# One free list of steps in place of a periodic schedule, in a fused decoder layer

## The diff under test

`FIRST`, `SCHED` and `LAST` go; `ORDER` is one list of 910 letters (350 f, 256 x, 264 y, 40 z), as many of each as before. Each stream's own steps keep their order, and no step's instructions are altered; what differs is where the steps of one stream stand among those of the others, and the periods are no longer alike. In the old list the first x ends at place 80 and the first y begins at place 82; in the new one at 78 and 83. Later streams begin within three places of where they began (x of chunk 1 eight places sooner).

```diff
-SCHED = ("z y f y f y f z z y y z y z y f y x f f x y y x f x x f f x f x f f x x y f x f f f y f f f x x x f "
-         "x f x f y x f x y f x y f x y x f x f y x y f f y x f f f f f y x f f x f y f y f x y f f x f y x f "
-         "x y f f y f y y f x x y x y y y f f y f").split()
-FIRST = ("f f f f x f f f x x f x x f x f x f f x f x f x f f f f f x f f x f x f x x f x f x f x f f f x f f "
-         "f f f x f f x f x f x f f f x f x f x f x x f f x f x f f x x f").split()
-LAST = ("z y y z z y y z y z y y y x x x x x y x x y x x y y x y y y x x x x x y x y x y x y x y x y x y x y "
...
+ORDER = ("""
+f f f f x f f x x f x x f f x f f x f x f f x x f f f x x f x f f f x f f f x f x x f f x f x f x f f x f f x f x f f
+f x x f f f f x f f x f x f f x f x x x f f f f y y y x f y x y y f y y f x f f f y y x x f f x f x f f x x f x f y y
+f f f f f x x x f x f x y x f x f y f f y x y x f x y x f y x f f y f f f f f x y x x f y f f f y f x y f f y f f x f
+x y f y x f y f y x x y f f y x f y y y z y f f y z z y f y z y z f y x y y f x f x y x y f x f x f x f f f x x y x y
...
+""").split()
...
-        for s in FIRST + [s for s in SCHED if s != "z"] + 5 * SCHED + LAST:
+        for s in ORDER:
             assert next(live[s], "end") != "end", s
             each()
```

More of the change, by code:

```diff
@@ L37 @@
 NV = _o
-SCHED = ("z y f y f y f z z y y z y z y f y x f f x y y x f x x f f x f x f f x x y f x f f f y f f f x x x f "
-         "x f x f y x f x y f x y f x y x f x f y x y f f y x f f f f f y x f f x f y f y f x y f f x f y x f "
-         "x y f f y f y y f x x y x y y y f f y f").split()
-FIRST = ("f f f f x f f f x x f x x f x f x f f x f x f x f f f f f x f f x f x f x x f x f x f x f f f x f f "
-         "f f f x f f x f x f x f f f x f x f x f x x f f x f x f f x x f").split()
-LAST = ("z y y z z y y z y z y y y x x x x x y x x y x x y y x y y y x x x x x y x y x y x y x y x y x y x y "
-        "x y x y y x x x y x x y x x y y x y y y z y y y y y y y y z y y y y y y y y y z y y y y y y y z y y "
-        "y y y y y y y z z z z z z").split()
+ORDER = ("""
@@ new lines @@
+f f f f x f f x x f x x f f x f f x f x f f x x f f f x x f x f f f x f f f x f x x f f x f x f x f f x f f x f x f f
+f x x f f f f x f f x f x f f x f x x x f f f f y y y x f y x y y f y y f x f f f y y x x f f x f x f f x x f x f y y
+f f f f f x x x f x f x y x f x f y f f y x y x f x y x f y x f f y f f f f f x y x x f y f f f y f x y f f y f f x f
+x y f y x f y f y x x y f f y x f y y y z y f f y z z y f y z y z f y x y y f x f x f y x y x f x f x f f f x x y x y
+f f f x f f x x x f f f x f y x f x f x f y x y x f f f x y y y x f f x y f f f f f x y f y f x f y f y x f y f f x f
@@ new lines @@
+f f y f y f y x f x x x y y y x y f y f y f z f y y f y z z y y y z y z f x y f f f f x y y x x f f f x f x x f x x x
+y f f y f x f x x f f f x x y x f y x f y x f f x f y x f f y f x y f x f y f x f f f y f f y x f f y f y x f y f f x
+f x f y x f f x y y y f x y x f y x y f f y y f f z y y f y z z y f y z y z x y y f f f f x y y x x f f x f x x f f x
+f f x x f y f y f f f x y f x f f x f x f x y x x f y x x y x x f f y y f f y x f f f f f f y x f y x y f f x f x y f
+f x y f f y f f x x y x y f y x f y x y y y f f f y z y f y f y z z y y f z f y z x y y f x x f f y x x y x x f f y f
@@ new lines @@
+f f x x x y f f x f x f f f f x x f f x f y x x f y f f x y f x y x f y f x y f y x f f f x f f f f y x y f x y f x f
+y f f x f f y f x y f x x y y f f y y x y x y f f y y f z y f y f y z y y z y f z z x y f y f x f y y f x x x f x f x
+f f f x x x y f f f f x f f y f x x f f x f x y x f f y x f y x x y x f x y f x y x f y f y f f f f f x f f x f y f y
+f y f f y x x f f f y y f x f y x f y x x y x y y y f f y z y y z y y z y z z y f x y y x x x x y x x y x x y y x y y
+x x y x x x y x y x y x y x y x y x y x y x y x x y x x y y x x x x y y y x y y y z y y y y y y y y y y y y z y y z y
@@ L51 @@
+y y y y y y y y y y y y y z y y y y z y z z z z z
+""").split()
 class Arena:
```

## What the kernel has to compute

```python
def reference(x, mem, ...):
    h = layer_norm(x, ln_in_g, ln_in_b)
    z = h @ w_in                                 # 1024 x 1536
    y_s5 = s5_mixer(z[..., :512], ...)           # diagonal state space, scan, GELU, GLU
    y_lru = rglru_mixer(z[..., 512:1024], z[..., 1024:], ...)   # conv of width 4, gated recurrence
    y = concatenate([rms_norm(y_s5, g_s5), rms_norm(y_lru, g_lru)])
    h = layer_norm(ALPHA * h + y @ w_mix_out, ln1_g, ln1_b)
    mem_n = layer_norm(mem, mem_ln_g, mem_ln_b)  # 256 memory tokens
    ca = memory_cross_attention(h, mem_n, w_q, w_k, w_v, w_o)   # 4 heads
    h = layer_norm(ALPHA * h + ca, ln2_g, ln2_b)
    ff = square(relu(h @ w_ff1)) @ w_ff2         # 1024 -> 4096 -> 1024
    return layer_norm(ALPHA * h + ff, ln3_g, ln3_b)
```

## Where the time went without the edit

| | |
|---|---|
| time, median of 3 runs | 2050.69 us (2049.82 to 2059.11) |
| span of the profiled execution, slowest core | 2051.8 us (cores 2036.7 to 2051.8) |
| TensorE matmuls busy | 1766.0 us, 86% |
| VectorE busy | 1371.4 us, 67% |
| ScalarE busy | 1093.3 us, 53% |
| GpSimd busy | 348.8 us, 17% |
| mean granted TensorE clock of the slowest core | 0.943 |

### Its profile

One profiled execution on the slowest core, in us unless ns is written; L12 is line 12 of the kernel. 1 busy time (PEld: TensorE's weight loads), 2 busy tenths in 40 slices (PEclk: granted clock), 3 DMA queues, 4 the chain that ended last, 5 costly groups with the idle time before them and its releaser, 6 DMA issues.

```text
span 2051.8 us, 30141 instructions; the slowest of 8 cores (2036.7 to 2051.8 us)
## 1 busy us (share of the span) xinstructions
PE 1766.0 (86%) x9427; PEld 843.7 (41%) x9596; DVE 1371.4 (67%) x2217; ACT 1093.3 (53%) x1738; POOL 348.8 (17%) x485
## 2 busy tenths in 40 slices
PE   2847675699798999999999999999999999899995
PEld 0633232244443454444443444444444444344442
DVE  6675475757777588856786688758875778434533
ACT  6646365545556556545664565556565565343412
POOL 0120222222201401121111211130113011100100
PEclk8868887799999999999999999999999999999998
DMA  8475767588897645574557554564556453533352
GB/s 184 122 185 131 243 191 154 156 258 211 226 197 263 226 158 174 179 256 149 196 183 227 196 196 165 204 235 157 183 185 224 169 199 132 180 123 126 142 168 78
DMA packets 73146, 376.21 MB, mean 183 GB/s; under 512 B 10016, under 2 KB 10272, under 8 KB 38560
## 3 DMA queue, kind: packets, MB, share of 16 engines
q1 hardware_dynamic: 59808, 332.58, 46.7%
q0 software_dynamic: 13184, 41.70, 11.6%
HBM read 328.89 MB, written 68.16 MB: 194 GB/s over the span
## 4 chain that ended last, share of the span: by engine, by line
PE 67%; DVE 11%; DMA 7%; issue 6%; ACT 6%; POOL 2%; SPq 0%; DVEq 0%; ACTq 0%; another core or an unknown queue 0%; POOLq 0%
PE bank L443 35%; PE bank L663 19%; DMA R<-sc_z 2%; PE bank L360 2%; DMA UG<-U 2%; POOL UG L1588 2%; PE bank L492 2%; DVE R L887 1%; ACT R L1288 1%; PE bank L356 1%; PE bank L638 1%; PE bank L401 1%; PE bank L593 1%; DVE xc L898 1%; PE bank L430 1%
## 5 line engine op out<-in xcount | busy, mean ns | idle before, releaser
L443 PE MATMUL bank<-h2b,ring 128*128 128x512 bf16 x2012 | 461.8, 385 | 33.3 <-ACT rl L1502 16.5
L663 PE MATMUL bank<-ffb,ring 128*128 128x512 bf16 x2002 | 448.9, 379 | 6.0 <-DVE ffb L1141 3.6
L1601 POOL TENSOR_SCALAR R<-R,vecs 128x512 f32<-128x512 f32 x192 | 188.1, 991 | 802.7 <-ACT h2b L1288 403.0
L443 PEld LDWEIGHTS bank<-h2b,ring 128*128 128x128 bf16 x2048 | 201.5, 99 | 278.8 <-issue 50.8
L663 PEld LDWEIGHTS bank<-ffb,ring 128*128 128x128 bf16 x2048 | 200.3, 98 | 243.8 <-issue 6.1
L1141 DVE TENSOR_TENSOR ffb<-rl 128x512 bf16<-128x512 f32 x256 | 171.4, 689 | 165.7 <-ACT rl L1502 165.3
L1502 ACT ACTIVATE rl<-bank 128x512 f32<-128x512 f32 x256 | 147.0, 592 | 168.5 <-PE bank L443 150.5
L443 PE MATMUL bank<-ba,ring 128*128 128x512 bf16 x987 | 225.4, 382 | 4.2 <-ACT ba L1288 2.3
L443 PE MATMUL bank<-hb,ring 128*128 128x512 bf16 x759 | 173.3, 385 | 30.0 <-ACT hb L1288 24.0
L443 PEld LDWEIGHTS bank<-ba,ring 128*128 128x128 bf16 x1024 | 99.6, 98 | 120.4 <-issue 6.0
L1080 DVE SCALAR_TENSOR_TENSOR R<-R,bank 128x512 f32<-128x512 f32 x128 | 86.0, 683 | 86.9 <-PE bank L443 51.4
(11 more groups left out here) (254 smaller groups left out, 2651.0 us busy)
## 6 DMA issues: line engine op xcount, KB each, us to landing
ring<-bf_ff1a SPq DMA_DIRECT2D x28, 1024.0 KB, 4.9
ring<-bf_ff2a SPq DMA_DIRECT2D x28, 1024.0 KB, 6.6
ring<-bf_ff1b SPq DMA_DIRECT2D x28, 1024.0 KB, 5.9
ring<-bf_ff2b SPq DMA_DIRECT2D x28, 1024.0 KB, 5.6
ring<-sc_c SPq DMA_DIRECT2D x28, 896.0 KB, 5.1
ring<-bf_in SPq DMA_DIRECT2D x21, 1024.0 KB, 6.8
xt<-xT SPq DMA_DIRECT2D x16, 1024.0 KB, 7.6
sc_z<-xt SPq DMA_DIRECT2D x8, 2048.0 KB, 12.8
```

The lines of the kernel that those rows point to most:

```text
L443: ins = PE.matmul(b[:], w[:, m % 4, kt, :], rhs(kt), start=kt == 0, stop=kt == 7)
L663: ins = PE.matmul(b[:], w[:, m % 2, kt, :], ffb[:, kt, :], start=kt == 0, stop=kt == 15)
L1601: POOL.tensor_scalar(out=r[:, kt, :], in0=r[:, kt, :], scalar1=vc(gname, kt), scalar2=vc(bname, kt), op0=ALU.mult, op1=ALU.add).then_inc(S ...
```

## Timing with the edit

Run time went up by 1.6%.

| | before | after |
|---|---|---|
| time, median | 2053.73 us (four runs, 2049.82 to 2059.11) | 2086.58 us (four runs, 2083.45 to 2088.70) |
| ratio, 95% interval | | 1.0165 (1.0141 to 1.0189): slower, by under 2% |
| span of the profiled execution, slowest core | 2051.8 us | 2082.3 us (cores 2056.7 to 2082.3) |
| TensorE matmuls busy, core 7 | 1775.2 us | 1797.2 us |
| VectorE, ScalarE busy, slowest core | 1371.4, 1093.3 us | 1378.2, 1100.1 us |

What follows compares the result with a forecast made beforehand. The prediction took TensorE as the bound, with only its waits to win or lose: 2050.7 - 3 (opening) - 9 (steady part) = about 2039 us, range 2020 to 2058.

Steps and rivals of the forecast that it cites:

- Bound by TensorE and by what it waits for: Where the list acts: TensorE busy 197.84 of 210 us per steady period; only waits change, no instruction or byte removed.
- The steady part wins 7 to 15 us of its 73 us of waits: Six steady periods, about 12 us of TensorE waits each: the new list hides a tenth to a fifth.
- Opening, 3 us off: Opening, 330 to 400 us: first x ends two places sooner, bringing the first y forward a little; 3 us less.
- Nothing much changes in the last chunk: Last chunk: only one stream is left there, so not much changes; no term in the forecast.
- the sum: Whole kernel: 2050.7 less 3 (opening) less 9 (steady part), about 2039 us.
- The way to the other side that was named: Six periods: a badly put step stalls all four streams, adding 20 us, about 2070 us; slower by over 0.5%: chance 0.15.

## Afterwards

### Why the prediction was wrong

**Main cause.** The new order makes the six steady periods 40.4 us longer (1368.8 instead of 1328.4 us, mean of the cores), and its opening and its end give back 7.2 and 6.5 us. With the new order in the periods alone they took 37.8 us more; with the new opening alone the program was faster (0.9971 of the time before, 0.9950 to 0.9992), and with the new end alone as well (0.9973, 0.9950 to 0.9997). At places 82 to 795 of the list, which are these periods but for a few steps at either end, TensorE waits 110.2 us instead of 81.5 and is busy 10.7 us longer for the same matmuls. The waits grew because the new order puts steps of VectorE and ScalarE whose input is not there yet ahead of the evictions that free TensorE's banks.

**Bound by TensorE and by what it waits for: right.** TensorE does the same matmuls, and its longer waits and busy time (28.7 and 10.7 us) make up the loss of the periods. The work is not quite unchanged, though: ScalarE loads its function tables 59 times instead of 53. The periods without an additional load are longer too, by 21.5 us in four.

**The steady part wins 7 to 15 us of its 73 us of waits: this step failed, in its sign.** The prediction argued that the waits are short links that a different neighbour in the list can hide, and that the gain would be small but a gain, since the streams begin at nearly the same places. The 73 us were sized rightly (about 72 us from the first y to the seventh). But the neighbour matters on the other engines too, and eight places were enough. A step placed early puts its VectorE and ScalarE instructions early into queues that go in order; where its input is not there, the evictions of other streams stand behind it. The clearest case: the new list puts the first residual of chunk 1 among the first steps of the first y. VectorE waited 8.01 us for it, ScalarE 10.34 us at the next square, and TensorE 4.15 us for a ReLU eviction that had been ready to run. The wait begins with a transfer, the reload of that residual, whose two halves landed 24.0 us after their issue in the median instead of 11.1. The list before has that residual later, VectorE waits 5.07 us there, and it costs TensorE 0.31 us at most. With this piece and one more of the first period put back, that period fell from 240.5 to 227.0 us. There is no single such place: waits over 0.8 us went from 32 to 45 per core, those for ScalarE from 43.8 to 56.5 us, those for VectorE from 31.0 to 45.3 us, those that a transfer ended directly only from 6.7 to 8.1 us. With the later parts of the other five periods put back, the six took 15.5 us less.

**Opening, 3 us off: right in its direction, too small.** The first y began 7.2 us sooner. The prediction took the gain from x ending two places sooner; the 13.51 us in which TensorE waited for the reshaped S5 output are what went most. The last projection of x now runs while that transfer is under way, and the transfer lands after 7.3 us in the median instead of 19.8; why it is quicker was not tried. Other waits grew (for the LRU squares from 5.5 to 9.5 us on core 7), so that 7 us of the 13 remained. The gain lasted to the end when the opening was changed alone.

**Nothing much changes in the last chunk: wrong by 6 us.** Steps of y, x and z are live where it begins. A wait of 6.6 us for the residual of the last x fell to 1.9 us, and the end took 6.4 us less with this part alone.

**What the sum left out.** Some of the longer waits also lower the clock: behind the 4.15 us it was granted at 1.2 GHz for 6.8 us and the 8 matmuls took 0.45 us each, and those a few us later, at 2.4 GHz, 0.22 us each. The Trainium skill, TensorE: Matmul & The Clock Gate, Part 1, says that the array's clock passes at half or at full rate and that activity releases it; the trace agrees, with 0.45 and 0.22 us a matmul. Over the six periods the time at the lower level rose from 43.6 to 56.0 us, which can hold at most 6.2 of the 10.7 us of longer busy time; it was not tried by itself.

**The way to the other side that was named** (one step out of place stalls all streams, about 2070 us) had the mechanism and the wrong wait. The wait for the reshaped output did not come back in the periods: it was 2.6 us in all six before and 3.6 us after.

**What stays open.** The loss is not a plain sum over places. With two pieces of the first period put back, 6.3 of the 13.5 us were lost again in the second, at the squares of an input that had not landed yet, and 3.2 us in the four behind it, which were not followed up. With the start of the second period put back too, that period went from 235.0 to 229.0 us and the mean span of the cores from 2068.0 to 2063.7 us, while the time of the slowest core did not resolve the step. About a quarter of the loss in the periods (the 10.7 us of busy time) is put down to the waits and the clock by argument alone, and how much of the waits comes from slower transfers rather than from the places of the steps was not separated.

### What to carry to other kernels

Where several streams share in-order engines, a step's place is read on every engine: ask what stands behind it in the queues of VectorE and ScalarE while its input is on the way, and put a step whose input comes from a transfer or a slow engine behind the evictions that free TensorE's banks. This steady schedule left 6% of TensorE's time idle and had little to win and as much to lose, while the opening and the end, with their longer waits, gained 6 to 7 us each: change and time such pieces apart. Pieces of two orders that have taken the same steps at their cuts can be joined, which shows within one run where a new order pays; a join can bring a wait of its own (4.4 us here).

### What was not expected of the hardware

A wait of 4 us on TensorE can cost more than itself: behind the 4.15 us the granted clock was 0.50 for 6.8 us. In this kernel 28.7 us of additional waits came with 10.7 us of additional busy time for the same matmuls, the granted clock of the first period on core 7 falling from 0.97 to 0.94.

The order of steps on ScalarE also sets how often it loads its function tables: 59 times instead of 53 for the same activations, at 1.28 us each.
